# Attention scores from 64-row halves: q and k parts kept in the projection's rows, both maps in one step

## The chip, the cores and the metric

The kernel runs on all 8 cores of one Trainium2 chip. The cores don't talk to each other: each computes the layer for its own 256 of the 2048 tokens, after reading all tokens up to its own. The metric is the device time of the slowest core in microseconds.

## The reference

One decoder layer with two mixers on the same normalised input, cut to what the change touches:

```python
proj = rmsnorm(x, norm_w) @ w_in          # 1024 -> gq gk gv gz gb ga dq dk dv dz
# group A: gated DeltaNet, 4 heads x 128 (conv, chunked recurrence over all tokens)
# group B: differential attention, 4 heads; q and k are 2 x 64 wide, v is 128
s = einsum("bqhcd,bkhcd->bhcqk", q, k) * 64**-0.5      # c = the two maps, d = 64
s = where(dist >= 0, s - slope * dist, -inf)
p = softmax(s); p = p[:, :, 0] - lam * p[:, :, 1]
o = einsum("bhqk,bkhd->bqhd", p, v)
out = rmsnorm(x + concat(gated o_a, gated o_b) @ w_out, final_norm_w)
```

A head of group B thus has two score maps, each a product over 64 channels.

## The kernel before

Each core holds the transposed, normalised input of all 2048 tokens as two f16 parts (`xTh`, `xTl`, a high and a low part) and makes every f32-like product out of three f16 ones: high x high, high x low, low x high. The four heads are worked off one after another. For each head TensorE projects 512 tokens at a time (units `conv`, `dk`, `dv`, `dq`, `z`; 24 matmuls for each 128 or 512 columns, cut into pieces), and between the pieces it does the small work of the DeltaNet recurrence (`y`, `z2`, `s1`, `s2`, `s3`, `gram`, transposes), of the attention of this core's two query blocks t = 0, 1 (`sc` scores, `ex` exponentials, `pr`/`prg` combination of the maps, `pt` transposes, `pv` the product with v) and at the end the output projection (`wol`, `wo`, `oa`, `ob`).

The order isn't found at run time. `schedule()` gives every step a position on one line (one unit of position is one projection piece), and each engine (TensorE, ScalarE, VectorE, GpSimd, the queue SP) walks through its steps in that order, waiting on semaphores. A position lasts some 2 to 3 us. Scores of head h and query block t start at `base = at + SCORES[h] + t * (LAG["pv"] + 0.2)`: the four key blocks b of map m = 0 stand at base, +1, +2, +3, those of map 1 four positions later (`LAG["map"]`), `ex` at +4.2 and +8.2, `pr` at +10.

The q and k of a head's two maps come out of one projection with map 0's 64 channels in rows 0 to 63 of the bank and map 1's in rows 64 to 127. ScalarE writes the high part (line 1044 is its helper `a_`), VectorE the low part (line 1297 is its helper `lo`). Both move the rows: `KK[:, m, :]` holds for map m the 64 high rows and the 64 low rows of k together in 128 rows; `QA[:, m, :]` holds the high part of q twice (in both halves), `QB[:, m, :]` the low part twice. A key block so takes two ScalarE and two VectorE operations of 64 rows, a head's q four and four. A score block is then two 128-row matmuls into one bank (line 982):

```python
for q, start in ((QA, True), (QB, False)):
    mm = pe.matmul(dst[:, 0:n * P], q[:, m, t * P:(t + 1) * P], KK[:, m, first * P:(first + n) * P], start=start, stop=not start)
```

VectorE takes the block out with the key positions added and the row maximum beside it (lines 1570 and 1574, into `SC`), after the fourth block of a map it reduces the maxima (line 1578) and multiplies them by the slope (line 1580); ScalarE's `ex` waits for that.

PSUM has eight banks. Two (`PJ`) carry projections, scores, `pv`, `gq` and the output; two (`TB`) turn over among the transposes (`xb`, `tv`, `tk`, `oq`, `pt`, `ota`, `otb`). A unit's first matmul waits until the bank's user before it has been taken out (`pj_wait`, `turn_wait`, `freed`, `turn_freed`); `place_units` and `TURN_UNITS` number the users in schedule order. Other lines named below: 786 projection matmuls, 908 to 931 inversion (`y`, `z2`), 945/958/967 the recurrence's three matmuls a chunk, which alternate with VectorE's `Rt` (1524) and `S` (1541) and ScalarE's `vn`; 735 the load of a block of `w_out` into `wst`, which ScalarE and VectorE then split.

Of the kernel before, what the change touches and what calls it, by code (L numbers as in the profile page):

```python
# [128 lines left out]
def schedule():  # L129
# [3 lines left out]
    def add(pos, *step):  # L133
        steps.append((pos, len(steps), step))
# [22 lines left out]
    for h in range(H):  # L157
# [46 lines left out]

        for t in range(OT):
            base = at + SCORES[h] + t * (LAG["pv"] + 0.2)
            for m in range(2):
                for b in range(NG):
                    add(base + LAG["map"] * m + LAG["sc"] * b, "sc", h, t, m, b)
                add(base + LAG["map"] * m + LAG["ex"], "ex", h, t, m)  # L210
            add(base + LAG["pr"], "pr", h, t)
            for b in range(NG):
                add(base + LAG["prg"] + LAG["prg_step"] * b, "prg", h, t, b)
                add(base + LAG["pt"] + LAG["pt_step"] * b, "pt", h, t, b)
            add(base + LAG["pv"], "pv", h, t)
            add(base + LAG["pvf"], "pvf", h, t)
            pvf_at[t] = base + LAG["pvf"]
# [66 lines left out]

def unit_key(step):

    return step[:3] if step[0] in ("conv", "dk", "dv", "dq", "z") else step


# [84 lines left out]
def build(nc, x_d, w_d, wba_d, conv_d, wout, norm_w, a_log, dt_bias, gdn_norm_w, lambda_q1, lambda_k1, lambda_q2,  # L374
# [3 lines left out]
    with ctx:  # L378
        def sb(name, shape, dt=F32):
            return ctx.enter_context(nc.sbuf_tensor(name, shape, dt))  # L380
# [37 lines left out]
        QA = sb("QA", [P, 2, OWN], F16)  # L418
        QB = sb("QB", [P, 2, OWN], F16)
# [110 lines left out]
        def freed(key):  # L530

            kind, h = key[0], key[1]
            if kind in ("oa", "ob"):
                return f_ev, out_unit(*key)
            if kind == "conv":
                return raw_ready, conv_index(h, key[2]) + 1
            if kind in ("dq", "dk"):
                return kq_lo, 2 * (kq_unit(key) + 1)
            if kind == "dv":
                return v_lo, NG * h + key[2] + 1  # L540
            if kind == "z":
                return z_silu, h + 1
            if kind == "gq":
                return aq_s, h + 1
            if kind == "sc":
                return score, score_count(*key[1:])
            return ao_sb, OT * h + key[2] + 1

        def turn_freed(key):

            if key[0] == "xb":
                return x_lo, key[1] + 1
            if key[0] == "gates":
# [15 lines left out]
        def kq_unit(key):  # L569
            return KQ_UNITS[key]  # L570

        def score_count(h, t, m, b):

            return 5 * (2 * (OT * h + t) + m) + b + 1 + (b == NG - 1)
# [186 lines left out]
        def _(pe):  # L761
# [28 lines left out]
            for kind, *a in ORDER["tensor"]:  # L790
# [180 lines left out]
                        pe.wait_ge(o1_sb, OT * h + c + 1)  # L971
                        pe.matmul(OO, AQ[:, c, :], vn[:], start=True, stop=True).then_inc(o2_mm, 1)
                elif kind == "sc":
                    h, t, m, b = a
                    key = (kind, *a)
# [66 lines left out]
        def _(act):  # L1042
# [7 lines left out]
            for kind, *a in ORDER["scalar"]:  # L1050
# [67 lines left out]
                elif kind in ("dk", "dq"):  # L1118
# [4 lines left out]
                    n = kq_unit(key)  # L1123
                    src, done, value = pj_bank(key)
                    act.wait_ge(done, value)

                    wait(act, score, 10 * OT * h)
                    for part in range(2):
                        rows, cols = slice(64 * part, 64 * part + 64), slice(b * BLK, (b + 1) * BLK)
                        if kind == "dk":  # L1130
                            a_(KK[rows, part, cols], src[rows, :], scale=1.0 / W_SCALE).then_inc(kq_hi, 1)
                        else:
                            a_(QA[0:64, part, :], src[rows, 0:OWN], scale=headc[rows, h, 0:1])
                            a_(QA[64:P, part, :], src[rows, 0:OWN], scale=headc[rows, h, 0:1]).then_inc(kq_hi, 1)
                elif kind == "dv":
                    h, b, p = a
                    if p < PIECES[kind] - 1:
# [90 lines left out]
                        a_(junk[:, 2, :], oc[:, c, :], ACT.Square, accum_out=sm[:, 64 + c:65 + c]).then_inc(o_sq, 1)  # L1228
                elif kind == "ex":
                    h, t, m = a  # L1230
                    n = 2 * (OT * h + t) + m
                    act.wait_ge(nbias, n + 1)
# [54 lines left out]
        def _(dve):  # L1287
# [80 lines left out]
            for kind, *a in ORDER["vector"]:  # L1368
# [61 lines left out]
                elif kind in ("dk", "dq"):  # L1430
# [5 lines left out]
                    for part in range(2):  # L1436
                        rows, cols = slice(64 * part, 64 * part + 64), slice(b * BLK, (b + 1) * BLK)
                        other = slice(64 - 64 * part, P - 64 * part)
                        dve.wait_ge(kq_hi, 2 * kq_unit(key) + part + 1)
                        if kind == "dk":  # L1440
                            op = lo(KK[other, part, cols], src[rows, :], 1.0 / W_SCALE, KK[rows, part, cols])
                        else:
                            for to in (slice(0, 64), slice(64, P)):
                                op = lo(QB[to, part, :], src[rows, 0:OWN], headc[rows, h, 0:1], QA[rows, part, :])
                        op.then_inc(kq_lo, 1)
                elif kind == "dv":
                    h, b, p = a
                    if p < PIECES[kind] - 1:
# [107 lines left out]
                    dve.scalar_tensor_tensor(out=osb[:, c, 0, :], in0=oc[:, c, :], scalar=sm[:, 68 + c:69 + c],  # L1556
                                             in1=gz[:, 0, c, :], op0=ALU.mult, op1=ALU.mult).then_inc(o_fin, 1)
                elif kind == "sc":
                    h, t, m, b = a
                    src, done, value = pj_bank((kind, *a))  # L1560
                    first, n = key_groups(t)[b]
                    done_before = 5 * (2 * (OT * h + t) + m)
                    dve.wait_ge(done, value)
                    dve.wait_ge(late_in, 16 * LATE)

                    wait(dve, ao_sb, OT * h + t)
                    at = 24 + 5 * (2 * t + m)
                    front = n if b < NG - 1 else n - 1
                    cols = slice(first * P, (first + front) * P)
                    dve.tensor_tensor_reduce(SC[:, m, cols], src[:, 0:front * P], keys[:, cols], 1.0, -3e38, ALU.add,  # L1570
                                             ALU.max, sm[:, at + b:at + b + 1]).then_inc(score, 1)
                    if b == NG - 1:
                        cols = slice((first + front) * P, (first + n) * P)
                        dve.tensor_tensor_reduce(SC[:, m, cols], src[:, front * P:n * P], diag[:, t, :], 1.0, -3e38,
                                                 ALU.add, ALU.max, sm[:, at + b + 1:at + b + 2]).then_inc(score, 1)
                        dve.wait_ge(score, done_before + 5)
                        i, n = 2 * t + m, 2 * (OT * h + t) + m
                        dve.tensor_reduce(sm[:, 16 + i:17 + i], sm[:, at:at + 5], AX, ALU.max).then_inc(rowmax, 1)
                        dve.wait_ge(rowmax, n + 1)
                        dve.tensor_scalar(sm[:, 12 + i:13 + i], sm[:, 16 + i:17 + i], headc[:, h, 2:3], None, ALU.mult)\  # L1580
                            .then_inc(nbias, 1)
                elif kind == "pr":
                    h, t = a
                    n = OT * h + t
# [250 lines left out]
```

## Time and profile before

| | us |
|---|---|
| median of 3 runs | 896.57 (892.29 to 900.69) |
| span of the profiled execution, slowest core | 889.3 |
| spans of the eight cores | 880.0 to 889.3 |
| TensorE busy | 736.8 (83%) |
| VectorE busy | 526.8 (59%) |
| ScalarE busy | 348.5 (39%) |
| GpSimd busy | 229.8 (26%) |

The span runs from the first to the last instruction of the slowest core; the runs' time is some 7 us longer. Matmuls are pipelined and their ends are modelled, so the time that a matmul takes from TensorE is read from the starts of neighbours, not from its own duration. Rows that name "idle before" give the wait of that engine and who ended it.

### The profile page before, as it was taken

Reading aid. Unit: us, or ns where it says so; the run is one execution under the profiler, and the core shown is the slowest. Engines: PE = TensorE matmul, PEld = TensorE weight load, DVE = VectorE, ACT = ScalarE, POOL = GpSimd, SP = SyncE. Lnnn points to the kernel's source line nnn. Section 1 sums busy time; section 2 is a strip of 40 time slices with the busy share of each in tenths; the row PEclk is TensorE's granted clock in tenths of the full one; section 3 lists DMA queues with packets and bytes.
Section 4 is the critical chain, followed back from the end, with each engine's and each line's share of the span. In section 5 each row is a group of like instructions: output and inputs, shape, how many; then the busy total and the mean of one; then the engine's idle time right before and its main releaser. Section 6 shows DMA issues by size and latency. Waiting matters only on the chain. (4 is left out here: it accounts for less than half of the span.)

```text
span 889.3 us, 16236 instructions; the slowest of 8 cores (880.0 to 889.3 us)
## 1 busy us (share of the span) xinstructions
PE 736.8 (83%) x6093; PEld 543.2 (61%) x6093; DVE 526.8 (59%) x1209; ACT 348.5 (39%) x766; POOL 229.8 (26%) x472
## 2 busy tenths in 40 slices
PE   1588858897698987989889988999899788897684
PEld 1355635576665643879657545898666458895551
DVE  2476654647678556456577556465885464466724
ACT  3364342334445322334353333353543323254511
POOL 2122025261211354311121627111205371102011
PEclk9989969989999998999999999999999999999998
DMA  5632021212201103012010121030100221012301
GB/s 174 232 127 72 1 61 53 49 50 63 63 25 29 30 23 82 25 60 67 4 50 15 27 56 61 31 97 1 53 15 16 64 70 37 1 51 94 106 25 47
DMA packets 46076, 49.05 MB, mean 55 GB/s; under 512 B 28912, under 2 KB 33712, under 8 KB 45872
## 3 DMA queue, kind: packets, MB, share of 16 engines
q1 hardware_dynamic: 46000, 48.02, 18.1%
q8 instruction: 49, 0.80, 0.4%
q14 instruction: 27, 0.22, 0.1%
HBM read 40.90 MB, written 7.11 MB: 54 GB/s over the span
## 5 line engine op out<-in xcount | busy, mean ns | idle before, releaser
L786 PE MATMUL bank<-xTh,W 128*128 128x512 f16 (+2 forms) x896 | 286.1, 375 | 2.5 <-ACT raw L1044 2.2
L786 PE MATMUL bank<-xTl,W 128*128 128x512 f16 (+2 forms) x448 | 168.3, 376 | 0.0
L786 PEld LDWEIGHTS bank<-xTh,W 128*128 128x128 f16 x896 | 90.3, 101 | 84.9 <-issue 14.8
L786 PE MATMUL bank<-W,xTh 128*128 128x128 f16 x1280 | 116.1, 220 | 2.0 <-DVE W L1297 1.2
L786 PE MATMUL bank<-W,xTl 128*128 128x128 f16 x640 | 112.0, 220 | 0.0
L786 PEld LDWEIGHTS bank<-W,xTh 128*128 128x128 f16 x1280 | 101.9, 99 | 4.2 <-DVE W L1297 1.4
L1741 POOL TENSOR_TENSOR TU<-TC,block 128x512 f32<-128x512 f32 x32 | 46.1, 1465 | 148.4 <-PE bank L958 131.7
L1509 DVE COPY_PREDICATED TU<-level,bank 128x512 f32<-128x512 uint8 x64 | 45.1, 726 | 38.6 <-PE bank L926 38.5
L786 PEld LDWEIGHTS bank<-xTl,W 128*128 128x128 f16 x448 | 45.0, 100 | 32.9 <-issue 3.7
L908 PE MATMUL bank<-TU,A 128*128 128x128 f32 x384 | 57.1, 296 | 9.6 <-POOL TU L1741 5.2
L908 PEld LDWEIGHTS bank<-TU,A 128*128 128x128 f32 x384 | 53.1, 209 | 16.2 <-POOL TU L1741 7.5
L786 PEld LDWEIGHTS bank<-W,xTl 128*128 128x128 f16 x640 | 63.0, 98 | 0.0
L1570 DVE CUSTOM_DVE_ANT_0 SC<-bank,keys 128x512 f32<-128x512 f32 x64 | 40.8, 638 | 32.5 <-PE bank L982 31.7
L1044 ACT ACTIVATE Ys<-bank 128x512 f32<-128x512 f32 x48 | 28.6, 596 | 74.3 <-PE bank L908 74.3
L1297 DVE SCALAR_TENSOR_TENSOR kkv<-bank,kkv 64x512 f16<-64x512 f32 (+1 forms) x48 | 33.1, 689 | 39.2 <-ACT kkv L1044 38.6
L1297 DVE SCALAR_TENSOR_TENSOR W<-wst,W 128x512 f16<-128x512 f32 x64 | 46.1, 728 | 12.7 <-ACT W L1044 12.2
L924 PE MATMUL bank<-TU,Ys 128*128 128x128 f32 x256 | 50.3, 278 | 0.0
L926 PE MATMUL bank<-Ys,TU 128*128 128x128 f32 x256 | 49.9, 277 | 0.0
L1044 ACT ACTIVATE kkv<-bank 64x512 f16<-64x512 f32 (+1 forms) x48 | 28.4, 592 | 52.3 <-PE bank L786 51.8
L1420 DVE SCALAR_TENSOR_TENSOR Cv<-raw,cw,Cv 128x512 f32<-128x512 f32 x48 | 47.8, 996 | 1.4
L1044 ACT ACTIVATE raw<-bank 128x512 f32<-128x512 f32 (+1 forms) x36 | 20.7, 574 | 65.8 <-PE bank L786 65.7
L1044 ACT ACTIVATE vn<-bank 128x128 f32<-128x128 f32 x64 | 17.8, 278 | 68.9 <-PE bank L958 68.7
(211 smaller groups left out, 1439.1 us busy)
## 6 DMA issues: line engine op xcount, KB each, us to landing
wst<-in_w SPq DMA_DIRECT2D x32, 512.0 KB, 3.6
SC<-in_x SPq DMA_DIRECT2D x16, 512.0 KB, 5.7
A<-g_scr SPq DMA_DIRECT2D x16, 256.0 KB, 4.1
a_scr<-A SPq DMA_DIRECT2D x16, 256.0 KB, 2.2
wst<-in_w_out SPq DMA_DIRECT2D x8, 512.0 KB, 3.3
keys<-in_c_keys SPq DMA_DIRECT2D x1, 1024.0 KB, 8.1
A<-a_scr SPq DMA_DIRECT2D x64, 8.0 KB
TC<-t_scr SPq DMA_DIRECT2D x16, 64.0 KB, 4.1
```

The lines of the kernel that those rows point to most:

```text
L786: mm = pe.matmul(dst, lhs, rhs, start=start, stop=stop)
L908: mm = pe.matmul(SQ[:, c * P:(c + 1) * P], A[:, GC * g + c, :], TU[:, g % 2, 1, c, :], start=True, stop=True)
L924: pe.matmul(ZB[half][:, c * P:(c + 1) * P], Ys[:, 2 * half + c, :], T_[:, 2 * half + c, :], start=True, stop=True)
L926: mm = pe.matmul(ZB[half][:, (2 + c) * P:(3 + c) * P], T_[:, 2 * half + c, :], Ys[:, 2 * half + c, :], start=True, stop=True)
L1044: return nc.scalar.activation(out_, in_, func, **kw)
L1297: return dve.scalar_tensor_tensor(out=dst, in0=src, scalar=scale, in1=hi, op0=ALU.mult, op1=ALU.subtract)
L1420: op = dve.scalar_tensor_tensor(out=dst, in0=src, scalar=tap_w, in1=dst, op0=ALU.mult, op1=ALU.add)
L1509: op = dve.copy_predicated(TU[:, g % 2, :, cs, :], level[:, v, :, :][:, :, None, :].to_broadcast([P, 2, 2, P]), ZB[half][:].rearrange("p ( ...
L1570: dve.tensor_tensor_reduce(SC[:, m, cols], src[:, 0:front * P], keys[:, cols], 1.0, -3e38, ALU.add, ALU.max, sm[:, at + b:at + b + 1]).the ...
L1741: op = pool.tensor_tensor(TU[:, g % 2, side, :, :].rearrange("p c (b j) -> p c b j", b=NB), rows, mask, ALU.mult)
```

## The change

The parts of q and k stay in the rows in which the projection leaves them. `KK[:, 0, :]` is now the high part of both maps (map 0 in rows 0 to 63, map 1 in rows 64 to 127), `KK[:, 1, :]` the low part; `Q2` holds q in the same way and `QA`, `QB` go. A key block takes one ScalarE and one VectorE operation of 128 rows, a head's q one and one. A score step now carries both maps: six matmuls of 64 rows, three products a map (high x high, low x high, high x low), alternating between the maps, map 0 into the `PJ` bank as before and map 1 into a `TB` bank. VectorE takes both out in the same step, and the reduction and the slope product are done once for both maps. In `schedule()` map 1's blocks move to the positions of map 0's.

```diff
-            for m in range(2):
-                for b in range(NG):
-                    add(base + LAG["map"] * m + LAG["sc"] * b, "sc", h, t, m, b)
+            for b in range(NG):
+                add(base + LAG["sc"] * b, "sc", h, t, b)
+            for m in range(2):
                 add(base + LAG["map"] * m + LAG["ex"], "ex", h, t, m)
...
+    elif _step[0] == "sc":
+        TURN_UNITS[(*_step[:3], 1, _step[3])] = len(TURN_UNITS)
...
-                    pe.wait_ge(kq_lo, 2 * (max(kq_unit(("dk", h, b)), kq_unit(("dq", h, 0))) + 1))
-                    pj_wait(pe, key)
-                    dst, done, _ = pj_bank(key)
-                    for q, start in ((QA, True), (QB, False)):
-                        mm = pe.matmul(dst[:, 0:n * P], q[:, m, t * P:(t + 1) * P], KK[:, m, first * P:(first + n) * P],
-                                       start=start, stop=not start)
-                    mm.then_inc(done, 1)
+                    pe.wait_ge(kq_lo, max(kq_unit(("dk", h, b)), kq_unit(("dq", h, 0))) + 1)
+                    pj_wait(pe, (kind, h, t, 0, b))
+                    turn_wait(pe, (kind, h, t, 1, b))
+                    banks = (pj_bank((kind, h, t, 0, b)), turn_bank((kind, h, t, 1, b)))
+                    for p, (q_part, k_part) in enumerate(((0, 0), (1, 0), (0, 1))):
+                        for m in range(2):
+                            rows = slice(64 * m, 64 * m + 64)
+                            mm = pe.matmul(banks[m][0][:, 0:n * P], Q2[rows, q_part, t * P:(t + 1) * P],
+                                           KK[rows, k_part, first * P:(first + n) * P], start=p == 0, stop=p == 2)
+                            if p == 2:
+                                mm.then_inc(banks[m][1], 1)
...
-                    for part in range(2):
-                        rows, cols = slice(64 * part, 64 * part + 64), slice(b * BLK, (b + 1) * BLK)
-                        if kind == "dk":
-                            a_(KK[rows, part, cols], src[rows, :], scale=1.0 / W_SCALE).then_inc(kq_hi, 1)
-                        else:
-                            a_(QA[0:64, part, :], src[rows, 0:OWN], scale=headc[rows, h, 0:1])
-                            a_(QA[64:P, part, :], src[rows, 0:OWN], scale=headc[rows, h, 0:1]).then_inc(kq_hi, 1)
+                    if kind == "dk":
+                        a_(KK[:, 0, b * BLK:(b + 1) * BLK], src[:], scale=1.0 / W_SCALE).then_inc(kq_hi, 1)
+                    else:
+                        a_(Q2[:, 0, :], src[:, 0:OWN], scale=headc[:, h, 0:1]).then_inc(kq_hi, 1)
...
+                    if kind == "dk":
+                        lo(KK[:, 1, cols], src[:], 1.0 / W_SCALE, KK[:, 0, cols]).then_inc(kq_lo, 1)
+                    else:
+                        lo(Q2[:, 1, :], src[:, 0:OWN], headc[:, h, 0:1], Q2[:, 0, :]).then_inc(kq_lo, 1)
...
+                    for m in range(2):
+                        src, done, value = (pj_bank if m == 0 else turn_bank)((kind, h, t, m, b))
+                        at = 24 + 5 * (2 * t + m)
+                        dve.wait_ge(done, value)
...
+                        dve.tensor_reduce(sm[:, 16 + 2 * t:18 + 2 * t],
+                                          sm[:, at:at + 10].rearrange("p (m b) -> p m b", m=2), AX, ALU.max)\
+                            .then_inc(rowmax, 1)
```

## Rows read from the trace of the kernel before

**Rows 1.** Cores: the two dies, median span and mean granted TensorE clock.

```profile
die 0 (median of its cores): 887.8 us, clock 0.957
die 1 (median of its cores): 883.0 us, clock 0.958
```

**Rows 2.** The page: its first line, and part 1: busy time, share and instructions of each engine.

```profile
span 889.3 us, 16236 instructions; the slowest of 8 cores (880.0 to 889.3 us)
...
PE 736.8 (83%) x6093; PEld 543.2 (61%) x6093; DVE 526.8 (59%) x1209; ACT 348.5 (39%) x766; POOL 229.8 (26%) x472
```

**Rows 3.** Windows by stage: length, each engine's busy time, granted clock, DMA.

```profile
200.00:780.00 580.00, 512.88 (x4234) 384.90 (x4233) 357.12 (x851) 229.68 (x526) 163.50 (x332) 0.98 0.15 41
780.00:889.30 109.30, 78.64 (x630) 58.55 (x627) 60.32 (x134) 39.32 (x79) 9.35 (x22) 0.93 0.19 66
```

**Rows 4.** The chain that ended last, from 787 us on: start, duration, what.

```profile
787.43 3.62 DMA wst<-in_w_out
791.07 1.07 ACT xTh L1044
792.16 1.24 DVE xTl L1297
...
821.58 3.27 DMA wst<-in_w_out
```

**Rows 5.** Timeline of TensorE around a score block: start, duration, line, operands.

```profile
203.02 0.38 PE L982 MATMUL bank<-kkv,QA 128*128 128x512 f16 x1
203.24 0.38 PE L982 MATMUL bank<-kkv,QB 128*128 128x512 f16 x1
203.45 0.39 PE L924 MATMUL bank<-TU,Ys 128*128 128x128 f32 x2
```

**Rows 6.** Line 982: durations in ns (least/median/most), first and last start, forms.

```profile
L982 PEld LDWEIGHTS bank<-kkv,QA x64: 95/98/151, 199.6 to 821.4; 128*128 128x128 f16 x64
L982 PE MATMUL bank<-kkv,QA x64: 326/379/634, 199.7 to 821.6; 128*128 128x512 f16 x56, 128*128 128x384 f16 x8
```

**Rows 7.** Windows: first halves of four score stretches (map 0's blocks).

```profile
199.60:211.60 12.00, 10.82 (x139) 10.07 (x138) 8.75 (x25) 4.89 (x16) 0.72 (x1) 1.00 0.22 56
...
241.00:251.30 10.30, 10.30 (x67) 6.96 (x65) 5.62 (x18) 1.37 (x5) 2.71 (x7) 1.00 0.02 6
...
429.40:438.20 8.80, 8.39 (x52) 5.24 (x50) 6.48 (x20) 1.63 (x4) 2.71 (x7) 1.00 0.02 4
...
614.70:624.60 9.90, 9.71 (x57) 6.20 (x56) 7.02 (x21) 3.38 (x10) 2.45 (x6) 1.00 0.03 7
```

**Rows 8.** ScalarE and VectorE writing k, v (`kkv`) and q: durations in ns.

```profile
L1044 ACT ACTIVATE kkv<-bank x48: 574/592/598, 60.4 to 798.4; 64x512 f16<-64x512 f32 x32, 128x512 f16<-128x512 f32 x16
L1297 DVE SCALAR_TENSOR_TENSOR kkv<-bank,kkv x48: 678/692/694, 61.6 to 799.8; 64x512 f16<-64x512 f32 x32, 128x512 f16<-128x512 f32 x16
...
L1044 ACT ACTIVATE QA<-bank,headc x16: 467/469/472, 194.0 to 637.5; 64x256 f16<-64x256 f32 x16
L1297 DVE SCALAR_TENSOR_TENSOR QB<-bank,headc,QA x16: 467/482/491, 195.0 to 638.6; 64x256 f16<-64x256 f32 x16
```

**Rows 9.** VectorE's score lines: line 1570's busy time in all, the small operations' durations.

```profile
0.00:889.30 889.30, 41.36 (x128) 0.96 0.19 55
...
L1578 DVE TENSOR_REDUCE sm<-sm x16: 157/158/159, 209.8 to 823.5; 128x1 f32<-128x5 f32 x16
...
L1580 DVE TENSOR_SCALAR sm<-sm,headc x16: 214/214/215, 210.0 to 823.7; 128x1 f32<-128x1 f32 x16
```

**Rows 10.** Timelines: q's operations and the TensorE waits that end after them.

```profile
267.82 1.98 DVE L1297 SCALAR_TENSOR_TENSOR QB<-bank,headc,QA 64x256 f16<-64x256 f32 x4
...
271.55 0.49 PE L945 MATMUL bank<-S,Ck 128*128 128x128 f32 x2 [2.99 <-DVE S L1541]
...
636.09 1.93 ACT L1044 ACTIVATE QA<-bank,headc 64x256 f16<-64x256 f32 x4 [0.17 <-PE bank L786]
...
638.37 0.49 PE L967 MATMUL bank<-vn,kd 128*128 128x128 f32 x2 [2.10 <-ACT vn L1044]
...
219.36 0.49 PE L958 MATMUL bank<-Rt,TU 128*128 128x128 f32 x2 [1.51 <-DVE Rt L1524]
```

More of the change, by code:

```diff
@@ L285, in unit_key @@
 def unit_key(step):
+    if step[0] == "sc":
+        return (*step[:3], 0, step[3])
     return step[:3] if step[0] in ("conv", "dk", "dv", "dq", "z") else step
@@ L537, in freed @@
             if kind in ("dq", "dk"):
-                return kq_lo, 2 * (kq_unit(key) + 1)
+                return kq_lo, kq_unit(key) + 1
             if kind == "dv":
@@ L552, in turn_freed @@
                 return x_lo, key[1] + 1
+            if key[0] == "sc":
+                return score, score_count(*key[1:])
             if key[0] == "gates":
@@ L572, in score_count @@
         def score_count(h, t, m, b):
-            return 5 * (2 * (OT * h + t) + m) + b + 1 + (b == NG - 1)
+            return 10 * (OT * h + t) + (2 * b + m + 1 if b < NG - 1 else 2 * b + 2 * (m + 1))
         def pj_bank(key):
@@ L973, in _ @@
                 elif kind == "sc":
[L974 to L975 removed]
+                    h, t, b = a
                     first, n = key_groups(t)[b]
[L978 to L984 removed]
+                    pe.wait_ge(kq_lo, max(kq_unit(("dk", h, b)), kq_unit(("dq", h, 0))) + 1)
[9 more added lines that the diff above has]
+                                mm.then_inc(banks[m][1], 1)
                 elif kind == "pt":
@@ L1122, in _ @@
                     key = (kind, h, b)
-                    n = kq_unit(key)
                     src, done, value = pj_bank(key)
@@ L1230, in _ @@
                     h, t, m = a
-                    n = 2 * (OT * h + t) + m
-                    act.wait_ge(nbias, n + 1)
+                    act.wait_ge(nbias, OT * h + t + 1)
                     cols = pv_blocks(t) * P
@@ L1435, in _ @@
                     src = pj_bank(key)[0]
[L1436 to L1445, printed above, removed]
+                    cols = slice(b * BLK, (b + 1) * BLK)
+                    dve.wait_ge(kq_hi, kq_unit(key) + 1)
+                    if kind == "dk":
+                        lo(KK[:, 1, cols], src[:], 1.0 / W_SCALE, KK[:, 0, cols]).then_inc(kq_lo, 1)
+                    else:
+                        lo(Q2[:, 1, :], src[:, 0:OWN], headc[:, h, 0:1], Q2[:, 0, :]).then_inc(kq_lo, 1)
                 elif kind == "dv":
@@ L1558, in _ @@
                 elif kind == "sc":
-                    h, t, m, b = a
-                    src, done, value = pj_bank((kind, *a))
+                    h, t, b = a
                     first, n = key_groups(t)[b]
-                    done_before = 5 * (2 * (OT * h + t) + m)
-                    dve.wait_ge(done, value)
                     dve.wait_ge(late_in, 16 * LATE)
                     wait(dve, ao_sb, OT * h + t)
-                    at = 24 + 5 * (2 * t + m)
                     front = n if b < NG - 1 else n - 1
-                    cols = slice(first * P, (first + front) * P)
@@ L1570, in _ @@
-                    dve.tensor_tensor_reduce(SC[:, m, cols], src[:, 0:front * P], keys[:, cols], 1.0, -3e38, ALU.add,
-                                             ALU.max, sm[:, at + b:at + b + 1]).then_inc(score, 1)
-                    if b == NG - 1:
[L1573 to L1581, printed above, removed]
+                    for m in range(2):
+                        src, done, value = (pj_bank if m == 0 else turn_bank)((kind, h, t, m, b))
+                        at = 24 + 5 * (2 * t + m)
+                        dve.wait_ge(done, value)
+                        cols = slice(first * P, (first + front) * P)
+                        dve.tensor_tensor_reduce(SC[:, m, cols], src[:, 0:front * P], keys[:, cols], 1.0, -3e38,
+                                                 ALU.add, ALU.max, sm[:, at + b:at + b + 1]).then_inc(score, 1)
+                        if b == NG - 1:
+                            cols = slice((first + front) * P, (first + n) * P)
+                            dve.tensor_tensor_reduce(SC[:, m, cols], src[:, front * P:n * P], diag[:, t, :], 1.0,
+                                                     -3e38, ALU.add, ALU.max, sm[:, at + b + 1:at + b + 2])\
+                                .then_inc(score, 1)
@@ new lines, in _ @@
+                    if b == NG - 1:
+                        at = 24 + 10 * t
+                        dve.wait_ge(score, 10 * (OT * h + t + 1))
+                        dve.tensor_reduce(sm[:, 16 + 2 * t:18 + 2 * t],
+                                          sm[:, at:at + 10].rearrange("p (m b) -> p m b", m=2), AX, ALU.max)\
+                            .then_inc(rowmax, 1)
+                        dve.wait_ge(rowmax, OT * h + t + 1)
+                        dve.tensor_scalar(sm[:, 12 + 2 * t:14 + 2 * t], sm[:, 16 + 2 * t:18 + 2 * t],
+                                          headc[:, h, 2:3], None, ALU.mult).then_inc(nbias, 1)
```

3 lines of the change are left out of this document (1 added, 2 removed).

## Prediction

> **What bounds the kernel now.** I read the cores first: both dies have the same mean granted clock and lie within 0.6% of each other, so the profiled core is typical [rows 1]. The page comes next: a span of 889.3 us, of which TensorE is busy 736.8, the most of any engine [rows 2]. Cut by stage, TensorE is busy 512.9 of the 580 us from 200 to 780, which leaves 67 us of idle time (11.6%), while VectorE is busy 62% of that stage and ScalarE 40%; after 780 us TensorE is busy only 72% [rows 3]. The chain of work that ended last shows what the end is made of: from 787 us it alternates between a `w_out` transfer, a ScalarE split and a VectorE split; seven transfers stand in it, the last at 821.58, so a round takes (821.58 - 787.43) / 6 = 5.7 us [rows 4]. So there are three regions. Up to about 200 us no score is computed. From 200 to 780 TensorE's instruction order sets the pace, broken by waits for VectorE and ScalarE. After 787 us the `w_out` rounds set it, and what TensorE saves there moves into idle time. The second query block of head 3 has its eight score units between 804 and 822 us, inside those rounds.
>
> **The change, part by part.**
>
> *Score matmuls.* Each (map, block) unit now has two 128-row matmuls. Starts at 203.02, 203.24 and then 203.45 for the next work: a 512-wide matmul takes the array 0.215 us and a unit 0.43 us, though its row shows 0.38 us a matmul, because matmuls are pipelined [rows 5]. There are 56 such units and 8 with 384 columns [rows 6]; by columns one of those takes 0.16 us a matmul and 0.33 a unit. Total 56 x 0.43 + 8 x 0.33 = 26.7 us. Afterwards there are 32 units of six 64-row matmuls, ordered rows 0-63 / rows 64-127 into two banks. No row of this trace has a 64-row matmul, so the cost is bounded from both sides. If the halves of a pair run side by side, a unit is three steps of 0.215, 0.65 us (0.49 for the narrow): 28 x 0.65 + 4 x 0.49 = 20.2 us, 6.5 us less. If they run one after the other it is 40.3 us, 13.6 us more. I take the first: a pair uses disjoint rows and disjoint banks, so neither of its halves depends on the other, and weight loads are already drawn under the matmul before them. The four units of head 3's last block lie under the `w_out` rounds: 4 x 0.21 = 0.8 us does not count. That leaves 5.7 us. In the first halves of the score stretches TensorE is busy 90% (head 0, first block) and 95 to 100% (second blocks of heads 0, 1 and 2) [rows 7]; behind most stretches there is a wait for VectorE or ScalarE [rows 10] into which part of the gain goes. I let seven tenths through: **-4.0 us**.
>
> *Edges.* A switch from 128-row to 64-row work may cost something at each end of a unit. The nearest rows are the switch from an f16 to an f32 matmul, which shows no gap (203.24 to 203.45) [rows 5], and, as upper bound, a matmul that has to finish alone (0.38 shown minus 0.215 of step, 0.16 us) plus an exposed weight load of 0.10 [rows 5, 6]: 0.26 us an edge, 0.52 a unit, 14.6 us over the 28 units that count. I take **0**, the nearest row, and keep the upper end for the rivals. The rule that speaks against this is in the Trainium skill, TensorEngine Tiling (Array Packing), Key Properties: changing the tiling mode drains TensorE. No row here shows what it costs; by it the sum would lie somewhere between the two ends.
>
> *Evacuation of dk and dq.* Today one key block takes two ScalarE copies of 64x512 (0.592 us each) and two VectorE operations (0.69); a head's q takes four and four of 64x256 (0.469 and 0.482) [rows 8]. A 128-row block takes the same time as a 64-row one: the x48 rows mix 32 operations of 64 rows with 16 of 128 rows (those of v), and their spreads are only 574 to 598 and 678 to 694 ns. So ScalarE loses 16 x 0.592 + 12 x 0.469 = 15.1 us and VectorE 16 x 0.69 + 12 x 0.482 = 16.8 us. The row maximum and its product go from 16 + 16 small operations to 8 + 8: 8 x (0.158 + 0.214) = 3.0 us less [rows 9]. Neither engine is the bound, so only what stood ahead of a TensorE wait counts. I found three such places [rows 10]. At 267.82 the four dq operations (1.98 us) stand ahead of the state update for which TensorE waits 2.99 us at 271.55: 1.5 us back. At 636.09 head 3's four dq copies (1.93 us on ScalarE) stand ahead of the `vn` for which TensorE waits 2.10 us at 638.37: 1.4 back. At 219.36 TensorE waits 1.51 us for an `Rt` that stands on VectorE behind map 1's last score block with its two small operations (0.158 and 0.214); that block moves four positions forward: 1.0 back. For the sixteen dk blocks I take the idle share of the stage, 11.6% of 11.0 + 9.5 us, as an estimate: 2.4 us. Together 6.3; what is late next (the next chunk's state update) takes some back, seven tenths again: **-4.4 us**.
>
> *Moved steps.* Four score positions now carry both maps, and the next four carry none. On TensorE the order only gets denser. On VectorE a position holds two `SC` operations, 41.4 us / 64 = 0.65 us each [rows 9], so 2.6 us more in the first half of each score stretch and 2.6 less in the second. VectorE was busy 8.75 of 12.0, 5.62 of 10.3, 6.48 of 8.8 and 7.02 of 9.9 us in the first halves of heads 0 (both blocks), 1 and 2 (second blocks) [rows 7]; with 2.6 more that is 95, 80, 103 and 97%. Queued behind the score steps on VectorE are the state update, `Rt` and the weight splits, for which TensorE waits. In three of the stretches I take one operation's delay, 0.65 us: **+2.0 us** (bounds: 0, since the second halves empty by as much, and 3 x 2.6 = 7.8). Map 1 now sits in a transpose bank: its matmul waits for the user two turns before, and the next transpose but one waits for VectorE. Neighbouring users in the schedule are two or more positions (over 4 us) away except for the score units themselves, one position apart, and these need 1.3 us of VectorE; I cost it at nothing. If VectorE's lead is gone, it is the same price as in the line above. The exponentials, the products, the DMAs and SP's order stay where they were; the last score position moves forward on VectorE but `early` is still read at its old place in SP's order, after the `w_out` rounds.
>
> **Sum.** -4.0 + 0 - 4.4 + 2.0 = -6.4 us on a span of 889.3, 0.7%. The median of the runs is 896.57, 7.3 us over the profiled span, and I let that distance stand: 890.2 us, **890**.
>
> **The rivals.**
>
> 1. *The edges cost what a drain costs.* For: an f16/f32 switch isn't a switch of rows, and every unit of the new kernel has one at each end, since units lie between 128-row matmuls. Against: nothing in the trace. At the upper bound, 14.6 us, eight tenths of it felt: +11.7 on the forecast, 902; at half price 896.
> 2. *The halves do not overlap* (the change does not do what it says; this one ends on the other side). Place: the score units. Price: +13.6 us, less 1.7 under the `w_out` rounds, nine tenths felt, +10.7 in place of -4.0: -4.4 + 2.0 + 10.7 = +8.3, 905; with any cost at the edges 910 or more. It decides from the point where a pair takes over 0.36 us instead of 0.215 (28 x 3 x 0.145 = 12 us eats all the rest). For: six instructions instead of four for both maps. Against: disjoint rows and banks. The Trainium skill, TensorE: Matmul & The Clock Gate, Part 3, says that matmuls on different row groups run together within a few ns; no row here shows it.
> 3. *VectorE becomes the bound of the packed stretches.* For: 95 to 103% in three of them. Against: the halves behind them are emptied by as much. -4.0 + 7.8 and no relief: +3.8, 900.
> 4. *The relief is larger.* 35 us leave the two engines for which TensorE waits; if a third of that is felt, -4.0 - 11.6 + 2.0 = -13.6, 883.
>
> **Chances and numbers.** Forecast 0.42, rival 1 0.22, rival 2 0.18, rival 3 0.08, rival 4 0.10. Within 1% (about what a measurement of this kernel can tell from no change) means 887.6 to 905.5. Faster: all of rival 4 and 0.17 of the forecast's spread (883 to 896), 0.27. Slower: 0.11 of rival 2, 0.05 of rival 1, 0.02 of rival 3, 0.18. The rest, 0.55, is within. The range goes from 882 to 905: 0.06 is left out below, 0.14 above (most of it rival 2 with edges).
>
> **What would show it.** Score matmuls in pairs whose starts lie a few ns apart and whose pairs step by 0.215 us: forecast; a step of 0.215 from each to the next: rival 2. From the last 128-row start before a unit to the first start behind it: 0.65 us and one step for the forecast, 0.2 to 0.5 more for rival 1. The waits at the places named above should shrink to under 1 us; VectorE should be busy 20 us less in all and ScalarE 15 less. VectorE over 95% in the first halves with TensorE waits for `S`, `Rt` or `SC` there is rival 3. The `w_out` rounds should keep 5.7 us. The forecast is wrong if a unit takes TensorE more than 0.9 us, or if the waits merely move to the next chunk.

## The result and the profile after

The changed kernel takes 886.96 us (median of 17 runs) beside 897.78 us for the kernel before on the same chips. Some executions of every kernel take some per cent longer, with a lower granted clock on the cores of one die; all ratios here leave them out. The ratio is 0.9885, 95% interval 0.9861 to 0.9910: 1.15% or 10.3 us faster. The forecast of 890 us was 3 us too high, and its way, faster, was right. Of the gain, 6.4 us were forecast and 10.3 measured. That the sum comes out as near as this is luck: two of its terms are wrong in opposite directions, as the runs below show.

Its page, first line and part 1 (as [rows 2]); the slowest core is now core 3, where it was core 0 before:

```profile
span 883.3 us, 16228 instructions; the slowest of 8 cores (868.9 to 883.3 us)
...
PE 741.7 (84%) x6157; PEld 538.4 (61%) x6157; DVE 506.8 (57%) x1165; ACT 331.4 (38%) x738; POOL 230.6 (26%) x472
```

VectorE is 20.0 us less busy and ScalarE 17.1 us; 20 and 15 were forecast. TensorE's busy time has not fallen.

Three views of the score steps follow: the score line (989 now, 982 before) as in [rows 6], then one score step on TensorE as in [rows 5], and the weight loads (`PEld`) around it:

```profile
L989 PEld LDWEIGHTS bank<-kkv,Q x192: 92/94/96, 193.0 to 799.9; 64*128 64x128 f16 x192
L989 PE MATMUL bank<-kkv,Q x192: 322/376/387, 193.0 to 800.1; 64*128 64x512 f16 x168, 64*128 64x384 f16 x24
```

```profile
201.31 0.22 PE L791 MATMUL bank<-W,xTl 128*128 128x128 f16 x1
201.46 0.82 PE L989 MATMUL bank<-kkv,Q 64*128 64x512 f16 x6
202.21 0.49 PE L972 MATMUL bank<-vn,kd 128*128 128x128 f32 x2
```

```profile
201.25 0.10 PEld L791 LDWEIGHTS bank<-W,xTl 128*128 128x128 f16 x1
201.45 0.33 PEld L989 LDWEIGHTS bank<-kkv,Q 64*128 64x128 f16 x6
202.21 0.30 PEld L972 LDWEIGHTS bank<-vn,kd 128*128 128x128 f32 x2 [0.42 <-issue]
```

Six matmuls are over 0.82 us after the first starts. Each shows 0.38, so the last starts 0.44 = 2 x 0.22 after the first: three pair steps, as forecast. Cut off 0.14 us into the step, at 201.60, the same view holds two started matmuls:

```profile
201.46 0.39 PE L989 MATMUL bank<-kkv,Q 64*128 64x512 f16 x2
```

But the step costs more than three pair steps. The 128-column matmul at 201.31 would free TensorE 0.055 us later, at 201.37; the step begins at 201.46, 0.09 late. The next work begins 0.75 us after that, not 0.65. The weight loads differ too: before, each was drawn under the matmul ahead of it; here the first load of the step and the first load behind it start only with their own matmul. So a step takes 0.75 + 0.09 = 0.84 us, and the two units that it replaces took 2 x 0.43 = 0.86. This step is typical: wherever the granted clock is full, the full-width steps of all eight cores have the same 0.75 us (least and median) and the same delay of 0.09 to 0.10 us in front.

The TensorE waits that the prediction named, as [rows 10], in the same order:

```profile
266.91 0.49 PE L950 MATMUL bank<-S,Ck 128*128 128x128 f32 x2 [0.71 <-DVE S L1540]
...
628.40 0.49 PE L972 MATMUL bank<-vn,kd 128*128 128x128 f32 x2 [0.51 <-ACT vn L1052]
```

```profile
215.16 0.49 PE L963 MATMUL bank<-Rt,TU 128*128 128x128 f32 x2 [0.70 <-DVE Rt L1523]
```

2.99, 2.10 and 1.51 us became 0.71, 0.51 and 0.70: 4.7 us less, where 3.9 were forecast. The `w_out` rounds, as [rows 4]:

```profile
775.92 3.18 DMA wst<-in_w_out
...
810.27 3.86 DMA wst<-in_w_out
```

(810.27 - 775.92) / 6 = 5.7 us a round, as before. Windows of four packed score stretches (head 0 first and second block, heads 1 and 2 second blocks), as [rows 7], each from its first score matmul until VectorE is done with the scores of both maps; the columns are length, busy time of TensorE, of its weight loads, VectorE, ScalarE, GpSimd, then granted clock and DMA:

```profile
193.00:206.50 13.50, 11.80 (x146) 9.26 (x146) 9.49 (x32) 4.09 (x14) 0.94 (x1) 1.00 0.15 50
238.10:249.40 11.30, 11.30 (x75) 6.39 (x75) 6.95 (x27) 1.37 (x5) 2.70 (x7) 1.00 0.03 7
424.10:434.90 10.80, 10.80 (x75) 6.19 (x73) 9.22 (x30) 1.62 (x4) 2.71 (x7) 1.00 0.02 6
605.00:617.40 12.40, 12.20 (x79) 6.77 (x79) 9.45 (x31) 3.35 (x9) 2.38 (x5) 1.00 0.02 7
```

VectorE is busy 70, 62, 85 and 76% there, where 95, 80, 103 and 97% were worked out. TensorE has hardly a gap in the last three.

**Where on the way the time went.** Cores of one execution differ by 7 to 15 us at the same place, so I read the start of the first score matmul of each stretch on all eight cores and take means (us from each core's first instruction):

| mean over 8 cores | before | after | difference |
|---|---|---|---|
| head 0, first block | 196.2 | 191.7 | -4.5 |
| head 0, second block | 237.2 | 234.9 | -2.3 |
| head 1, second block | 425.9 | 420.2 | -5.7 |
| head 2, second block | 610.5 | 602.4 | -8.1 |
| first of the seven `w_out` loads | 782.4 | 773.6 | -8.8 |
| span | 884.9 | 877.1 | -7.8 |

A large part is there before TensorE has done one score matmul. In this stage only the evacuation (the copies out of the PSUM bank into f16 parts) of head 0's four key blocks and its q differs. A mean over eight cores still moves by 1 or 2 us between executions (the same kernel in after_again has 193.5 us at the first score); TensorE's idle time before its first score matmul, added up from the traces, is a cleaner sign:

| mean over 8 cores, us | idle before the first score | idle from there to the `w_out` loads |
|---|---|---|
| before | 52.3 | 65.3 |
| after | 48.0 | 61.5 |
| relief_alone (both evacuations shortened) | 47.4 | 60.0 |
| relief_dk (key blocks alone) | 48.5 | 65.3 |
| relief_dq (q alone) | 52.8 | 63.4 |
| scores_alone (evacuation as before) | 52.9 | 65.9 |

The key blocks' evacuation gives back some 4 us ahead of the first score and, in these traces, nothing behind it; q's gives back some 2 us of TensorE's waits behind it.

### The profile page after: what moved, and what is told of

It reads as the page before. It is cut to its first block, busy times and chain, and to the rows that moved or that the text cites. A ratio compares the mean times of both kernels' runs of the same rounds, so it can differ in the third digit from the quotient of the medians.

```text
span 883.3 us, 16228 instructions; the slowest of 8 cores (868.9 to 883.3 us)
## 1 busy us (share of the span) xinstructions
PE 741.7 (84%) x6157; PEld 538.4 (61%) x6157; DVE 506.8 (57%) x1165; ACT 331.4 (38%) x738; POOL 230.6 (26%) x472
## 4 chain that ended last, share of the span: by engine, by line
PE 55%; DVE 17%; issue 8%; DMA 7%; ACT 7%; POOL 2%; SPq 1%; DVEq 0%; POOLq 0%; ACTq 0%
PE bank L791 26%; PE bank L913 4%; PE bank L929 3%; PE bank L1045 3%; PE bank L931 3%; DVE Cv L1423 3%; DMA wst<-in_w_out 3%; PE bank L1014 2%; PE bank L989 2%; PE bank L869 2%; DVE Ck L1423 2%; DMA SC<-in_x 2%; ACT xTh L1052 1%; PE bank L950 1%; PE bank L963 1%
## 5 line engine op out<-in xcount | busy, mean ns | idle before, releaser
L791 PEld LDWEIGHTS bank<-xTh,W 128*128 128x128 f16 x896 | 90.1, 101 | 80.9 <-issue 10.9
L1300 DVE SCALAR_TENSOR_TENSOR W<-wst,W 128x512 f16<-128x512 f32 x64 | 46.0, 729 | 13.9 <-ACT W L1052 13.6
L1569 DVE CUSTOM_DVE_ANT_0 SC<-bank,keys 128x512 f32<-128x512 f32 (+2 forms) x64 | 39.0, 638 | 23.1 <-PE bank L989 23.0
L929 PE MATMUL bank<-TU,Ys 128*128 128x128 f32 x256 | 52.1, 286 | 0.0
L929 PEld LDWEIGHTS bank<-TU,Ys 128*128 128x128 f32 x256 | 41.7, 200 | 4.1 <-issue 2.3
L1300 DVE SCALAR_TENSOR_TENSOR kkv<-bank,kkv 128x512 f16<-128x512 f32 x32 | 22.1, 690 | 38.1 <-ACT kkv L1052 38.0
```

The lines of the kernel that those rows point to most:

```text
L791: mm = pe.matmul(dst, lhs, rhs, start=start, stop=stop)
L929: pe.matmul(ZB[half][:, c * P:(c + 1) * P], Ys[:, 2 * half + c, :], T_[:, 2 * half + c, :], start=True, stop=True)
L1300: return dve.scalar_tensor_tensor(out=dst, in0=src, scalar=scale, in1=hi, op0=ALU.mult, op1=ALU.subtract)
```

## The experiments

Theory A: a score step costs what it did, and all gain is the shorter evacuation. Theory B, the prediction's: matmuls and evacuation bring about 4 us each and the packing costs 2. The runs fall into three groups of four kernels; each group ran on one chip together with the kernel before, and every ratio is to those runs.

**relief_alone**: the kernel before, evacuation in one operation each (the lines for a key block; q's are alike). Both maps' score matmuls then read the same q part, so the scores aren't the layer's, with the same number and size of matmuls.

```diff
-for part in range(2):
-    ...
-        a_(KK[rows, part, cols], src[rows, :], scale=1.0 / W_SCALE).then_inc(kq_hi, 1)
+a_(KK[:, 0, b * BLK:(b + 1) * BLK], src[:], scale=1.0 / W_SCALE).then_inc(kq_hi, 2)
...
+lo(KK[:, 1, b * BLK:(b + 1) * BLK], src[:], 1.0 / W_SCALE, KK[:, 0, b * BLK:(b + 1) * BLK]).then_inc(kq_lo, 2)
```

> The kernel before with only the evacuation of dk and dq changed: one ScalarE and one VectorE operation of 128 rows each. Score matmuls, their 128 rows, their positions and their bank stay; the scores are not those of the layer, because the parts of q and k no longer stand where the matmuls expect them. Theory A (the score steps gave nothing, since a unit of six 64-row matmuls takes 0.84 us of TensorE against 0.86 for the four before; the whole gain is relief of VectorE and ScalarE): ratio to before 0.987 to 0.990, as far as the whole change. Theory B (the prediction: relief 4.4 us, matmuls 4.0, packing costs 2.0): ratio 0.995.

Measured: 0.9862, interval 0.9769 to 0.9955. The middle value is theory A's; the interval reaches just past theory B's 0.995, so alone it doesn't exclude it. By its starts the gain comes where the change's does: 192.9 us at the first score (before 196.2), 774.3 at the `w_out` loads (782.4).

**scores_alone**: the changed score steps, evacuation of before.

```diff
-Q2[rows, q_part, t * P:(t + 1) * P]
+(QA, QB)[q_part][rows, m, t * P:(t + 1) * P]
```

> The changed kernel with the evacuation of before (two and two operations for a key block, four and four for a head's q, rows moved); the score steps stay as changed: six 64-row matmuls, both maps in one step, two banks. The scores are not those of the layer, because the parts stand in the old rows. Theory A: ratio to before 0.998 to 1.003. Theory B (matmuls -4.0, packing +2.0): 0.997 to 0.998. If the packed positions or the turn banks cost something, above 1.002.

Measured: 1.0016, interval 0.9971 to 1.0060. The new score steps, with their packing and their second bank, bring nothing that can be measured: +1.4 us, between -2.6 and +5.4. Theory B's 0.997 to 0.998 lies in the lower end of that interval. The first stretch of head 0 (to its second block) takes 43.7 us by mean starts, as after the change (43.2), where before took 41.0; it's won back later.

**full_rows**: the changed kernel, four 128-row matmuls a step.

```diff
-for p, (q_part, k_part) in enumerate(((0, 0), (1, 0), (0, 1))):
-    for m in range(2):
-        rows = slice(64 * m, 64 * m + 64)
-        ...
+for m in range(2):
+    for p in range(2):
+        mm = pe.matmul(banks[m][0][:, 0:n * P], Q2[:, p, t * P:(t + 1) * P],
+                       KK[:, m, first * P:(first + n) * P], start=p == 0, stop=p == 1)
```

> The changed kernel, but each map's score block by two 128-row matmuls into its bank (no 64-row matmul anywhere); the scores are not those of the layer, since the operands' rows hold both maps. Per step 4 x 0.215 = 0.86 us of TensorE, against 0.84 measured in the changed kernel's trace (0.75 and 0.09 of delay at the entry). Theory A (edges eat the overlap): the same time as the changed kernel within 0.2%, and no added 0.1 us at the entry and exit of a step. Theory B (pairs save 0.21 a unit): 0.4% slower than the changed kernel.

Measured: 0.9860 (0.9779 to 0.9942), and the changed kernel on the same chip 0.9867. The ratios differ by 0.07%, but the two intervals are too wide to exclude theory B's 0.4%. Its TensorE timeline and weight loads show a step without the edges:

```profile
202.16 0.22 PE L791 MATMUL bank<-W,xTl 128*128 128x128 f16 x1
202.21 1.03 PE L988 MATMUL bank<-kkv,Q 128*128 128x512 f16 x4
203.07 0.38 PE L972 MATMUL bank<-vn,kd 128*128 128x128 f32 x2
```

```profile
202.16 0.58 PEld L988 LDWEIGHTS bank<-kkv,Q 128*128 128x128 f16 x4
202.86 0.41 PEld L972 LDWEIGHTS bank<-vn,kd 128*128 128x128 f32 x2
```

The step begins 0.05 us after the matmul ahead and takes 0.86; the load behind it starts 0.21 us before its matmul. With 64 rows the entry is 0.15 and the step 0.75. From the start of the matmul ahead to the next work's start that is 0.91 against 0.90 us. The edges eat the overlap.

Two more readings. Against relief_alone (0.9862), this run adds only the packed positions, the second bank and the joint row maxima, with 128-row matmuls in both: no difference, within wide intervals. And head 0's first stretch takes 42.1 us here by mean starts. The kernel before and the four runs below with its score steps (relief_dk, relief_dq, relief_vector, relief_scalar) have 41.0 to 41.4, the runs with packed 64-row pairs 43.2 to 43.9 (the change, after_again, one_map_first, sooner_end, scores_alone).

**after_again**: the changed kernel, unchanged.

> The changed kernel as it is, beside the three others on the same chip: 0.986 to 0.991 of before by its own runs. Its trace gives the second set of eight cores for the starts of the score stretches.

Measured: 0.9867, interval 0.9768 to 0.9965, in line with 0.9885.

**relief_dk**: only the sixteen key blocks' evacuation merged.

```diff
+if kind == "dk":
+    a_(KK[:, 0, b * BLK:(b + 1) * BLK], src[:], scale=1.0 / W_SCALE).then_inc(kq_hi, 2)
+    continue
...
+lo(KK[:, 1, b * BLK:(b + 1) * BLK], src[:], 1.0 / W_SCALE, KK[:, 0, b * BLK:(b + 1) * BLK]).then_inc(kq_lo, 2)
```

> The kernel before with only the key blocks' evacuation changed (16 blocks, one ScalarE and one VectorE operation of 128 rows each; q's operations stay four and four); scores are not those of the layer. It takes 9.5 us from ScalarE and 11.0 from VectorE. If the gain goes by work removed (theory A1): 63% of the relief alone, ratio to before 0.991 to 0.993. If it comes from the long blocks of q's operations ahead of a wait (theory A2, the places that the prediction names): 0.996 or more. The first score of head 0 comes after four key blocks and one q, so with A1 it should start 2 to 3 us earlier than before.

Measured: 0.9913 (0.9879 to 0.9947), 7.8 us (4.8 to 10.9). The first score starts at 192.2, 4.0 us earlier than before. This is theory A1, with more in the first stage than it said; the key blocks alone bring more than the 4.4 us that the prediction gave the whole evacuation.

**relief_dq**: only q's, one and one instead of four and four.

```diff
+if kind == "dq":
+    a_(QA[:, 0, :], src[:, 0:OWN], scale=headc[:, h, 0:1]).then_inc(kq_hi, 2)
+    continue
...
+lo(QB[:, 0, :], src[:, 0:OWN], headc[:, h, 0:1], QA[:, 0, :]).then_inc(kq_lo, 2)
```

> The kernel before with only q's evacuation changed (4 heads, one and one operation instead of four and four); scores are not those of the layer. It takes 5.6 us from ScalarE and 5.8 from VectorE. Theory A1: ratio 0.995 to 0.996. Theory A2: 0.993 or less. The waits at 271.55 and 638.37 us of the trace of before should shrink by 1.4 us each under both.

Measured: 0.9935 (0.9897 to 0.9972), 5.8 us (2.5 to 9.3): between A1 and A2, and the interval holds both. The wait at the first named place is as short as after the change (core 7 of this run):

```profile
268.86 0.49 PE L945 MATMUL bank<-S,Ck 128*128 128x128 f32 x2 [0.70 <-DVE S L1555]
```

The two parts add up to 13.6 us and the relief of both gave 12.4, so as far as the intervals can tell the gains simply add.

**one_map_first**: the three products of map 0, then those of map 1.

```diff
-for p, (q_part, k_part) in enumerate(...):
-    for m in range(2):
+for m in range(2):
+    for p, (q_part, k_part) in enumerate(...):
```

> The changed kernel with the six matmuls in the order map 0, map 0, map 0, map 1, map 1, map 1; same products, same rows and banks. If halves of different rows overlap only as neighbours, one pair of the six overlaps and a step takes 5 x 0.215 + 0.10 = 1.18 us instead of 0.75: 0.43 us more in 28 steps outside the w_out rounds, 12 us of TensorE time. If TensorE's order sets the pace there, 1.0 to 1.4% slower than the changed kernel; if the time is hidden in waits, under 0.7%. If rows overlap however they are ordered, no difference.

Measured: 0.9888 (0.9855 to 0.9921), no different from 0.9885. It isn't that the time was hidden: the matmuls overlap as before. Four of the six have started by the window at 203.0 to 203.1:

```profile
202.80 0.61 PE L989 MATMUL bank<-kkv,Q 64*128 64x512 f16 x4
```

The first and the last of these four start 0.23 us apart, which is one pair step. The third outcome of the expectation, that order doesn't matter, is the right one.

**spread**: the four steps two positions apart.

```diff
-add(base + LAG["sc"] * b, "sc", h, t, b)
+add(base + 2 * LAG["sc"] * b, "sc", h, t, b)
-    add(base + LAG["map"] * m + LAG["ex"], "ex", h, t, m)
+    add(base + 7.2 + m, "ex", h, t, m)
```

> The changed kernel with its four score steps two positions apart instead of one (base, +2, +4, +6) and both exponentials after them (+7.2, +8.2). If the packing costs something (0.65 us of VectorE in three stretches, the prediction's +2.0 us), it is 0.2% faster than the changed kernel and the first stretch of head 0 loses the 2 us that it takes longer than before. If the packing costs nothing, the same within 0.2%; if the later exponentials cost more, slower by up to 0.3%.

Measured: 0.9956 (0.9926 to 0.9987), 0.7% behind the changed kernel's ratio, more than any outcome named. The first stretch of head 0 got longer (44.5 us), not shorter. So undoing the packing in this way doesn't pay. It doesn't show that packing is free: map 0's exponential moved back three positions here, and the run can't tell how much is that.

**same_rows**: all six matmuls on rows 0 to 63.

```diff
-rows = slice(64 * m, 64 * m + 64)
+rows = slice(0, 64)
```

> The changed kernel with all six matmuls of a step on rows 0 to 63 (map 1's products are made from map 0's rows, so map 1 is left out of the result); banks, sizes, order and counts stay. If overlap needs different rows, the six go one after the other: 6 x 0.215 = 1.29 us instead of 0.65, so a step takes TensorE 0.64 us more, 18 us over the 28 steps outside the w_out rounds. If seven to nine tenths of that are felt, as the prediction took: 1.4 to 1.8% slower than the changed kernel. If idle time takes it up, under 1%. If rows don't matter, no difference and starts as before.

Measured: 1.0062 (1.0023 to 1.0101). One score step of its slowest core, then the same view cut off 0.10 us into it:

```profile
212.51 1.47 PE L989 MATMUL bank<-kkv,Q 64*128 64x512 f16 x6
213.90 0.49 PE L972 MATMUL bank<-vn,kd 128*128 128x128 f32 x2
```

```profile
212.51 0.39 PE L989 MATMUL bank<-kkv,Q 64*128 64x512 f16 x1
```

One matmul started where the changed kernel has two, and the step takes 1.39 us instead of 0.75. So overlap needs different rows, and it's worth 0.64 us a step. Over 24 full and 4 narrow steps (three quarters) outside the `w_out` rounds that adds 17.3 us to TensorE; the ratio is 0.0177 above the changed kernel's, 15.9 us. About nine tenths of the added TensorE time is felt; with both intervals 0.7 to 1.2, so the seven tenths of the prediction are just at the edge.

**relief_vector** and **relief_scalar**: the kernel before with one engine's evacuation merged and the other's left at two and four. The lines for a key block, first relief_vector, then relief_scalar:

```diff
-a_(KK[rows, part, cols], src[rows, :], scale=1.0 / W_SCALE).then_inc(kq_hi, 1)
+a_(KK[rows, 0, cols], src[rows, :], scale=1.0 / W_SCALE).then_inc(kq_hi, 1)
...
+lo(KK[:, 1, b * BLK:(b + 1) * BLK], src[:], 1.0 / W_SCALE, KK[:, 0, b * BLK:(b + 1) * BLK]).then_inc(kq_lo, 2)
```

```diff
+a_(KK[:, 0, b * BLK:(b + 1) * BLK], src[:], scale=1.0 / W_SCALE).then_inc(kq_hi, 2)
...
-op = lo(KK[other, part, cols], src[rows, :], 1.0 / W_SCALE, KK[rows, part, cols])
+op = lo(KK[rows, 1, cols], src[rows, :], 1.0 / W_SCALE, KK[rows, 0, cols])
```

> The kernel before with VectorE's evacuation of dk and dq merged (one operation) and ScalarE's left at two and four; scores are not those of the layer. 16.8 us less VectorE work. If VectorE's queue is what TensorE waits for: ratio to before 0.988 to 0.991, the whole relief. If both engines matter by their work: 0.993.

> The kernel before with ScalarE's evacuation merged and VectorE's left at two and four; scores are not those of the layer. 15.1 us less ScalarE work. If VectorE's queue is what counts: ratio 0.997 to 1.0. If both matter by their work: 0.993.

Measured: 0.9945 (0.9917 to 0.9972) and 0.9959 (0.9928 to 0.9991), 4.9 and 3.7 us. Both engines count; VectorE isn't alone. Together 8.6 us, less than the 10.3 of the whole change or the 12.4 of the relief alone, but within their intervals. Ahead of the first score neither brings what both do: TensorE's idle time there is 51.6 and 54.3 us, against 52.3 before and 47.4 in relief_alone. These runs also speak on a rival: before, the evacuation moved rows as well, which no merged run does. In relief_scalar VectorE's operations of 64 rows stay in their rows and have the same medians (692 ns for k and v, 481 for q, as 692 and 482 before), so moving rows cost nothing.

**sooner_end**: the changed kernel with the last block's `ex` of map 1, `pr`, `prg`, `pt` and `pv` moved 2.5 to 3 positions forward.

```diff
+sooner = 3.0 if (h, t) == (H - 1, OT - 1) else 0.0
-add(base + LAG["pv"], "pv", h, t)
+add(base - sooner + LAG["pv"], "pv", h, t)
```

> The changed kernel with the last query block's exponential of map 1, the combination, the transposes and the product with v moved 2.5 to 3 positions forward, which the score steps at the first four positions now allow; they then fall into the w_out rounds, in which TensorE has idle time. If these 2.7 us of pv and 1.8 us of transposes leave the stretch behind the rounds: 0.3 to 0.5% faster than the changed kernel. If ScalarE's exponential then delays a w_out split, the rounds grow by up to 1 us and the gain halves.

Measured: 0.9931 (0.9900 to 0.9962): not the 0.3 to 0.5% faster that was expected, and by the ratios 0.5% slower than the changed kernel (the two intervals just touch). SP's issues on core 0 of both, of `final_norm_w`, which waits for that `pv`, and of the output; first the changed kernel, then this one:

```profile
835.59 0.33 SPq L759 DMA_DIRECT2D kkv<-in_final_norm_w  x1
867.55 2.63 SPq L762 DMA_DIRECT2D out<-SC  x2
```

```profile
831.95 0.33 SPq L760 DMA_DIRECT2D kkv<-in_final_norm_w  x1
876.05 2.63 SPq L763 DMA_DIRECT2D out<-SC  x2
```

So on this core the product with v is done 3.6 us sooner, and the output goes out 8.5 us later. `obn`, `otb` and `ob` of the last head take their positions from `pvf` and moved too; whether they now stand ahead of the recurrence's last chunk wasn't tried apart.

## Why the prediction was right or wrong

*The bound and the regions.* TensorE's order sets the pace in the score stretches: same_rows makes that more than an argument, as 17.3 us added to TensorE cost 15.9. The `w_out` rounds kept their 5.7 us. The region before the first score was wrongly left out of the account: about 4 us of the gain arise there (the first score starts 4.0 us sooner in relief_dk and 4.5 in the change; TensorE's idle time there falls by 3.8 and 4.3). On core 0 the waits of TensorE between 60 and 190 us show it; before, then relief_alone:

```profile
PE bank L864 <- DVE A L1490: 6.1, 1, 6.1
PE bank L813 <- DVE xTl L1383: 5.2, 7, 2.0
```

```profile
PE bank L864 <- DVE A L1504: 4.5, 1, 4.5
PE bank L813 <- DVE xTl L1389: 3.8, 7, 2.0
```

*Score matmuls, -4.0 us.* The pairs do overlap, so rival 2 is out: same_rows, with one start where the change has two, shows what rival 2 would have looked like. The Trainium skill says so in TensorE: Matmul & The Clock Gate, Part 3 (matmuls on different row groups run together), and the trace agrees: two matmuls of 0.38 us together take 0.39. A pair step of 0.22 us was forecast as 0.215. The share let through, seven tenths, may have been too low: same_rows gives nine, with an interval that starts at seven.

*Edges, 0 us.* **This term failed.** By the prediction's own sign, 0.2 to 0.5 us more from the last 128-row start to the work behind the step, this is rival 1 at its lower end: 0.90 us against 0.65 + 0.06. I took the nearest row, a switch from f16 to f32, and a switch of rows isn't like it. It costs 0.09 us going in and 0.10 coming out, 0.19 a step, 5.3 us over 28 steps, against 5.7 us that the overlap saves there. Each edge is about as long as one weight load (0.09 us); whether it is that load that TensorE waits for isn't shown. The 0.19 us are 37% of the bound of 0.52 that I kept for rival 1: a cost at each end of a step, as it said, but smaller than either of its prices (0.26 and 0.52). The trace agrees in direction with the rule of the Trainium skill (TensorEngine Tiling (Array Packing), Key Properties) that changing the tiling mode drains TensorE: the weight load that is otherwise drawn ahead waits at each change. Matmuls and edges together are worth 0.02 us a step, under 1 us in all, instead of 4.0.

*Evacuation, -4.4 us.* **This term was mis-sized**, by two to three times: 12.4 us alone, 7.8 + 5.8 in parts, 8.6 by engines; of the 10.3 for the whole change the score steps gave nothing that could be measured, so the evacuation gave all of it. The three named waits shrank by more than was said (4.7 against 3.9). What failed is the estimate for the sixteen key blocks: 11.6% of the work removed gave 2.4 us, seven tenths of it 1.7; they measured 7.8. A share of idle time says how often TensorE stands; it doesn't say how much of the work removed stood ahead of a wait. The share was also that of the wrong region: in relief_dk TensorE's waits shrink before the first score (52.3 to 48.5 us) and not behind it (65.3 in both). By mean spans (884.9 to 880.8) that trace places 4.1 of the 7.8 us; the interval of 7.8 begins at 4.8, so where the rest comes from, or whether there is one, stays open. For q, 1.5 + 1.4 with seven tenths let through gave 2.0; it measured 5.8, at least 2.5. Rival 4, one third of the 35 us removed, 11.6, had the size right, but its total of 883 kept the matmuls' 4.0.

*Packing, +2.0 us.* This term is neither shown nor refuted. scores_alone holds matmuls and new order together, +1.4 us; with -0.6 for the matmuls the order would cost 2.0, between -2.0 and +6.0. full_rows against relief_alone puts it at nothing, with wide intervals. The mechanism behind the term didn't come: VectorE isn't full. For heads 1 and 2 its work was reckoned well (6.48 + 2.6 and 7.02 + 2.6, against 9.22 and 9.45 us measured), but it was divided by the old length of the stretch, 8.8 and 9.9 us. The stretch has grown to 10.8 and 12.4; 4 x 0.42 = 1.7 us of that is TensorE's own, which now does both maps' matmuls in it. Rival 3, with 7.8 us and a full VectorE, is out. Head 0's first stretch grew by 2.2 us (41.0 to 43.2): with 128-row matmuls in the packed positions it is 42.1, so about half comes with the order or the second bank and half with the 64-row matmuls. How these take it isn't settled.

*The sum.* -0.6 for matmuls with edges, -9 to -14 for the evacuation and 0 to +2 for the new order stand against -4.0, -4.4 and +2.0. The forecast held by luck: edges taken at nothing and a relief taken too small offset each other.

## What to carry to other kernels

Before counting on 64-row matmuls side by side, put both edges into the sum: here 0.19 us a group, so a group of six gains nothing over four full ones. A longer one should (an estimate from these prices, not run). The layout that they allow can be worth more than the matmuls: merging evacuations that split a bank by rows halved the number of operations for k and quartered it for q at no cost, since an operation of 128 rows takes as long as one of 64, on engines that were 40 and 60% busy. Where engines walk through a fixed order with waits between them, work taken from one that is not the bound came back here at a quarter to a half of its time, and where it came back could be read from TensorE's waits by region, not from its idle share.

## What was not expected of the hardware

The order of matmuls on different rows made no difference: three of map 0 and then three of map 1 overlapped as well as the alternating order (four started within 0.23 us, 0.9888 against 0.9885). With one set of rows for all six, nothing overlapped (1.39 us a step). And a change between 128 and 64 rows let no weight load be drawn ahead and cost 0.09 us in and 0.10 us out, where a change between f16 and f32 with 128 rows costs nothing [rows 5].
